# Routing and experts in one stage, and a norm's shift and scale spread by TensorE

### What is the reference?

```python
def modulation(cond, w, b):
    m = jax.nn.silu(cond) @ w + b
    return jnp.split(m[..., None, :], MOD_CHUNKS, axis=-1)

def modulate(h, shift, scale):
    return h * (1 + scale) + shift
...
        sh1, sc1, gt1, sh2, sc2, gt2 = modulation(c, ada_w[l], ada_b[l])
        h = modulate(rms_norm(x, norm1_g[l]), sh1, sc1)
...
def moe(xf, router_w, router_b, w1, w3, w2, sw1, sw3, sw2):
    scores = jax.nn.sigmoid((xf @ router_w).astype(jnp.float32))
    _, idx = lax.top_k(scores + router_b.astype(jnp.float32), TOP_K)
    g = jnp.take_along_axis(scores, idx, axis=-1)
    g = g / (jnp.sum(g, axis=-1, keepdims=True) + 1e-20) * ROUTED_SCALE
    return routed_experts(xf, idx, g.astype(xf.dtype), w1, w3, w2) + swiglu(xf, sw1, sw3, sw2)
```

### What does the change do?

The routing stage now goes straight on into the experts' work on each engine, so that the list has 13 stages. Only where one engine needs what another one left does it wait: TensorE for the last copy out of the shared expert's banks, VectorE for the last stores of the shared expert's output, SyncE for the last shared product. In the modulation stage of layer 0, TensorE multiplies the rows of shift and scale by a column of the identity that is broadcast, which puts row 0 on all partitions; ScalarE and VectorE copy the result to SBUF. Row 1 still goes through DRAM. A drain is added after every second meeting.

```diff
         eng.wait_ge(self.stage_done, 5 * n)
+        if n % 2 == 0:
+            eng.drain()
...
         for s in range(4):
-            act.dma_start(m.modrow[L, :, s * BANK:(s + 1) * BANK],
-                          self.bank_row(self.ROW_AT)[32 * s:32 * s + 2, :]).then_inc(self.stored, 16)
-        act.wait_ge(self.stored, 64)
+            act.dma_start(m.modrow[L, 1:2, s * BANK:(s + 1) * BANK],
+                          self.bank_row(self.ROW_AT)[32 * s + 1:32 * s + 2, :]).then_inc(self.norm.mods, 16)
+        act.wait_ge(self.spread, 1)
+        self.nc.scalar.copy(m.bc[:, 0:D], m.ps[:, 3 * BANK:5 * BANK])
...
+        pe.wait_ge(self.ready, 1)
+        for pair in ((2, 3), (0, 1)):
+            for s in pair:
+                last = te.matmul(m.bank(1 + s), m.ident[:, 32 * s:32 * s + 1].broadcast_to([P, P]),
+                                 self.bank_row(self.ROW_AT), start=True, stop=True)
+            last.then_inc(self.spread, 1)
...
+        dve.wait_ge(self.spread, 2)
+        v.tensor_copy(m.bc[:, D:2 * D], m.ps[:, BANK:3 * BANK])
...
             if t == 1:
+                if L == 0:
+                    sp.wait_ge(self.mods, 64)
                 self.load_rows(sp, 1, self.mods_ctx)
...
-        self.load_rows(act, 0, self.mods)
+        if self.layer:
+            self.load_rows(act, 0, self.mods)
...
-        dve.wait_ge(self.mods, 16 * (3 if self.layer else 2))
+        if self.layer:
+            dve.wait_ge(self.mods, 48)
...
-        for i in range(2):
-            sp.wait_ge(self.ys[i], 8 * n)
-        sp.wait_ge(self.table, 16)
+        sp.wait_ge(self.down, n)
+        self.experts.sync(sp)
...
         self.experts.first_rows(pool)
+        self.experts.pool(pool)
...
+        pe.wait_ge(self.regs_in, 16)
+        self.experts.pe(pe, self.y_sb, n)
...
         y_out(n - 1)
+        self.experts.act(act)
...
         self.experts.first_lists(dve)
-
+        dve.wait_ge(self.regs_in, 16)
+        for i in range(2):
+            dve.wait_ge(self.ys[i], 8 * n)
+        self.experts.dve(dve)
...
-            if not first:
+            if first:
+                pe.wait_ge(banks_read, count)
+            else:
                 turn_h(b - 1)
...
-                  Route(m, 0, NT, experts[0]), experts[0],
+                  Route(m, 0, NT, experts[0]),
...
-                  Route(m, 1, LT, experts[1]), experts[1], output][:upto]
+                  Route(m, 1, LT, experts[1]), output][:upto]
```

More of the change, by code:

```diff
@@ L284 @@
     COLS = 4 * BANK
-    BIAS_AT, GAIN_AT, ROW_AT = 6 * KT * P, 6 * KT * P + BANK, 6 * KT * P + 2 * BANK
+    BIAS_AT, GAIN_AT, ROW_AT = 6 * KT * P, 6 * KT * P + BANK, 19 * BANK
     def __init__(self, m, layer, norm):
         super().__init__(m)
-        self.product, self.rows, self.biased, self.ready, self.stored = self.signals("mod", "product rows biased ready stored")
+        self.product, self.rows, self.biased, self.ready, self.spread = self.signals("mod", "product rows biased ready spread")
         self.layer, self.norm = layer, norm
@@ L1517, in __init__ @@
         self.layer, self.n, self.experts = layer, tiles, experts
+        self.mine += experts.mine
     def gt(self, at, n):
@@ L1943, in pool, with pe @@
         settle(pool, self.pool_settled)
-    def pe(self, pe):
+    def pe(self, pe, banks_read, count):
         m, te = self.m, self.nc.tensor
```

### Where does the old version spend its time?

How to read it: one execution, slowest core, us unless ns; L and a number is a source line. 1 busy time by engine, 2 the same in 40 slices (tenths; PEclk the granted TensorE clock), 3 DMA queues, 4 the chain that set the end, 5 groups by cost and what they waited for, 6 DMA issues and landing times. The chain is left out here.

```text
span 3124.3 us, 44477 instructions
## 1 busy us (share of the span) xinstructions
PE 2837.9 (91%) x12367; PEld 1229.0 (39%) x12368; DVE 1118.1 (36%) x1820; ACT 1184.6 (38%) x1332; POOL 976.4 (31%) x951
## 2 busy tenths in 40 slices
PE   3999989987999999999958998889889999999995
PEld 1445544443333333333315544445433333333332
DVE  1311215532333333333326633745612333333332
ACT  1211002212555555555532102742125555555550
POOL 1100010045455555445520000100065555545550
PEclk7999999998999999999988999999899999999997
DMA  8430356416988987999685102013168899999985
GB/s 336 182 142 1 120 199 239 182 64 250 310 288 298 327 318 249 380 366 323 184 289 210 38 1 58 1 62 141 49 223 292 294 363 355 366 382 365 362 310 182
DMA packets 152915, 710.65 MB, mean 227 GB/s; under 512 B 38438, under 2 KB 39746, under 8 KB 96132
## 3 DMA queue, kind: packets, MB, share of 16 engines
q1 hardware_dynamic: 91348, 539.96, 43.7%
q0 software_dynamic: 58160, 157.64, 19.1%
q10 hardware_dynamic: 3328, 12.08, 1.1%
HBM read 623.60 MB, written 121.52 MB: 238 GB/s over the span
## 5 line engine op out<-in xcount | busy, mean ns | idle before, releaser
L1950 PE MATMUL ps<-arena,bc 128*64 x2224 | 987.5, 597 | 41.9 <-issue 29.8
L1951 PE MATMUL ps<-ht,bc 128*64 128x512 f32 x2224 | 987.7, 597 | 0.0
L1909 POOL DMA_INDIRECT bc<-h,kv x580 | 585.5, 1010 | 223.7 <-issue 178.4
L2008 ACT COPY ht<-arena 128x2048 f32 x282 | 521.9, 1897 | 155.2 <-issue 89.8
L1950 PE MATMUL ps<-arena,st 128*64 x1112 | 511.7, 604 | 26.6 <-issue 18.9
L1950 PEld LDWEIGHTS ps<-arena,bc 128*64 128x64 f32 x2224 | 295.7, 138 | 604.3 <-issue 601.7
L1951 PE MATMUL ps<-ht,st 128*64 128x512 f32 x1112 | 511.7, 604 | 0.0
L1951 PEld LDWEIGHTS ps<-ht,bc 128*64 128x64 f32 x2224 | 295.7, 138 | 0.0
L2039 DVE STREAM_TRANSPOSE bc<-bc 128x1024 f32<-128x1024 f32 x141 | 290.2, 2058 | 10.4 <-DMA bc<-h,kv 9.1
L1950 PEld LDWEIGHTS ps<-arena,st 128*64 128x64 f32 x1112 | 154.6, 140 | 348.1 <-issue 348.1
L2022 ACT COPY ht<-arena 128x2048 f32 x139 | 264.2, 1901 | 42.7 <-DMA arena<-exp_w_down 37.8
(11 more groups left out here) (255 smaller groups left out, 2981.7 us busy)
## 6 DMA issues: line engine op xcount, KB each, us to landing
arena<-exp_w_gate SPq DMA_DIRECT2D x128, 1024.0 KB, 9.3
arena<-exp_w_up SPq DMA_DIRECT2D x128, 1024.0 KB, 15.9
arena<-exp_w_down SPq DMA_DIRECT2D x128, 1024.0 KB, 17.0
arena<-ada_w POOLq DMA_DIRECT2D x40, 1024.0 KB, 8.0
xres<-st SPq DMA_DIRECT2D x28, 512.0 KB, 3.5
arena<-y SPq DMA_DIRECT2D x28, 512.0 KB, 4.8
y<-gt SPq DMA_DIRECT2D x20, 512.0 KB, 5.9
bc<-h,kv POOLq DMA_INDIRECT x580
```

The source lines that it names most:

```text
L1909: g.indirect_dma_start(out=self.rows(parity)[:, c * 256:(c + 1) * 256], out_offset=None, in_=h2, in_offset=bass.IndirectOffsetOnAxis(ap=m. ...
L1950: te.matmul(out[0:UNIT], lhs[:, 0:UNIT], first, start=start, stop=stop)
L1951: return te.matmul(out[UNIT:P], lhs[:, UNIT:P], second, start=start, stop=stop)
L2008: a.copy(held[:, k], ring[:, k]).then_inc(self.held_gu, 1)
```

### How long did it take before?

| | before |
|---|---|
| median of 3 runs | 3126.18 us (3118.84 to 3129.6) |
| the profiled execution | 3126.06 us, span 3124.3 us |
| PE busy | 2837.9 us, 91% of the span |
| DVE, ACT, POOL busy | 1118.1, 1184.6, 976.4 us |
| L1950 and L1951, experts' gate and up products (bc), PE busy | 987.5 and 987.7 us, which overlap |
| idle of PE ahead of these L1950 | 41.9 us, of which "issue" 29.8 us |

### What was predicted before the run?

TensorE, busy for 91% of the span, was taken as the bound, so only its idling could be won: 3126 - 11 (start) - 22 (both borders) = 3093 us, 8 times in 10 between 3079 and 3109 us.

### Faster or slower?

Change in run time: -0.65%.

The changed kernel took 3103.2 us (median of 5 runs, 3100.4 to 3107.48), beside 3120.18 us before (5 runs, 3114.25 to 3129.6): a ratio of 0.9935, 95% interval 0.9919 to 0.9951. So it is faster by 0.65%, about 20 us; the medians alone lie 17.0 us apart. The spans of the two profiled executions lie further apart, 3124.3 and 3099.9 us, because the one of before was slower than its median and the one of after a little faster than its own.

What follows compares the result with a forecast made beforehand.

Steps and rivals of the forecast that it cites:

- The borders: Two borders between routing and experts: TensorE starts some 0.3 us after the transposition of the first rows, winning 9.9 and 8.9 us.
- The clock at the borders: First products after each border: with 5 us of idling instead of 14 to 15 the clock may stay up, 0 to 3 us each.
- The start: First product of layer 0's projection: starts between 55 and 62 us instead of 70.70 us; 11 us taken as gain.
- the 38 us forecast: Start of the kernel: four small products and two PSUM copies put shift and scale on all partitions near 38 us.
- the sum of bytes divided by 342 GB/s: Transfers ahead of the first product: 18.2 MB, 53 us at that rate; context rows and a further chunk add 6 us.
- Nothing later should take this back: After the borders: the weight stream starts as much earlier, so the 22 us taken for both should stay won.
- The size of the whole: Whole kernel: 3126 us less 11 us at the start and 22 us at the borders, 3093 us.
- The way to the other side: Experts' loop: longer code costs each of 139 blocks 0.35 us more, 49 us in all, giving 3142 us; slower had chance 0.03.

### Why was the prediction right in direction and too large in size?

The main cause of the gain: at the end of routing all engines met, and the meeting waited for GpSimd's drain, 12.37 us long in layer 0. It ended 6.5 us after the last of the other engines, SyncE, had arrived (5.8 us in layer 1). Joined, the experts' first product no longer waits for the meeting and starts 0.33 us after the transposition of its rows instead of 10.2 us (0.32 instead of 9.2 us in layer 1). Joining the stages alone made the kernel faster by 0.54% (0.38 to 0.71). Leaving out only GpSimd's drain in the two meetings, all stages kept, made it faster by 0.57% (0.4 to 0.73) and brought TensorE's start from 10.2 to 3.64 us behind the transposition. Spreading shift and scale by TensorE alone gave 0.23% (0.1 to 0.35).

Point by point:

- **The borders, 9.9 and 8.9 us: right.** The first product came 9.86 and 8.84 us closer to the transposition. The prediction read the gap between the two, and needed no knowledge of what filled it; that it was mostly GpSimd's drain came out only afterwards.
- **The clock at the borders, put at 0 to 3 us for each, 3.2 us in the sum (22 us for both were taken): too much, 0.1 and 0.9 us.** Up to the end of the first block 9.95 and 9.73 us were won, hardly more than the gaps. With 5.07 us of idling the first products still took 1.11 and 1.06 us, as after 15 us; in layer 0 seven products ran above 0.59 us, before and after. In layer 1 four did instead of six, but seven with the stages joined alone, where that border gave 8.39 us: the 0.9 us is no sure part of the gain. That the idling is the reason for the slow products was shown by filling it: then they took 0.59 us. The Trainium skill puts it so in "TensorE: Matmul & The Clock Gate", Part 1 (The HAM clock gate): "the default state is throttled, and activity releases the throttle"; the trace agrees, with 1.06 us after the idle stretch and 0.59 us after the filled one.
- **The start, 11 us with the first product between 55 and 62 us: 8.0 us, at 62.69 us.** Shift and scale stood on all partitions at 36.42 us, near the 38 us forecast. That most of the time won in VectorE's first step, 19.4 us, would be lost to the transfers was right; how they lose it was not. The step that failed is the sum of bytes divided by 342 GB/s, with the context rows and a further chunk added as 6 us. What set the start is the order of transfers: GpSimd asks for the weight chunks only when the norm stage begins, and the first product comes 24.1 us after that request in the kernel before and 25.0 us after it in the changed one. The 8.0 us won are the 8.9 us by which the stage begins sooner, less 0.9 us. With the 1 MB of context rows taken out of this stretch the product came 24.0 us after the request, 1.0 us sooner. What held it were eight broadcast rows of bias and gain, 1 MB that the sum did not count, ahead of the second chunk in GpSimd's queue; during their stretch the DMA engines, 90% busy or more, moved 198 to 231 GB/s. With them asked for later the first product started at 54.12 us. Then the third tile's load was late, so that its product came only 0.6 us sooner than in the changed kernel. The Trainium skill, "DMA: Bandwidth & Descriptors", under "Two DMAs through the same engine are not ordered", says that within one queue of an engine descriptors start in order; the move of the rows agrees, as the second chunk was there at 59.06 us with the rows ahead of it and at 50.63 us without.
- **"Nothing later should take this back" (said of the time won at the borders): not quite.** After the start and the borders the profiled span lost 3.3 us net. The largest piece, 5.0 us from the last block of layer 0 to the next norm, is mostly not the change's: it took 40.6 us in the profile of before, but 44.6 us with the spread alone and 44.9 us with only GpSimd's drain left out, where that stage is as before, and more than 44 us in every other run. About 1.2 us is a cost that only moved: SyncE now clears 42 semaphores behind the experts (1608.9 to 1611.3 us) where it cleared 23 (1624.1 to 1625.3 us), and the 19 of routing are among them.
- **The size of the whole.** 33 us were predicted and 17 us lie between the medians. Of the 16 us between, 3 are the start, 2.3 the borders, 3.3 the later losses, and 7.4 lie between the two profiled executions and the medians: the profile of before was 5.9 us above the median of its kernel, that of after 1.5 us below. That last part is no step of the prediction: the kernel before had a median of 3120.18 us in five runs and of 3127.69 us in nine others, so that the gain itself is known to some us only. The measured time is inside the range, but the gain, 17 us by the medians and 20 us by the ratio, is only some half of the one forecast.
- **The way to the other side, a loop of the experts slower by 0.35 us for each block, 49 us in all:** it did not happen. From first to last block the loops took 1.0 and 2.4 us less.

Still open: why GpSimd's drain lasts 5.6 us beyond its last gather (4.6 us in layer 1), when the rows of that gather were there 1.8 us after it in the run without the drain; and how much of the spread of the experts' loops (814.69 to 822.74 us in layer 0 over all runs, for the same work) is chance.

### What carries over to other kernels?

Where all engines meet, look at the sequencers' own records and find who comes last and why: here an engine that had asked for its last gather held four others for 6.5 us by draining behind its gathers, and for TensorE's wait the profile named only "issue". A start that is won ahead of full DMA queues is worth only what the transfers behind it allow. Find out when the needed transfer is asked for, write down every transfer that stands ahead of it in its own queue, small rows too, and then the next one that will be late. Count times from the start of their stage before two runs are compared: a stage that started 2.5 us later hid a gain of 1.0 us here. Read one profile's short or long piece against several runs before it is put down to a change.

### What did the runs show of the hardware that was not expected?

- GpSimd's drain behind eight indirect gathers took 12.37 us in layer 0 and 11.36 us in layer 1; it ended 5.6 and 4.6 us after the last gather's record.
- While eight broadcast rows, 1 MB in all, were under way, the DMA engines were 90% busy or more and moved 198 to 231 GB/s, half of the 381 to 448 GB/s in the same slices without them.
- After 5 us of idling TensorE's clock was at its low level of 1.2 GHz, as after 15 us (granted clock 0.50, products of 1.06 us instead of 0.59), and in a run where the clock had been kept up it fell in the second block behind waits of 0.94 and 1.97 us.
- Clears of semaphores on SyncE follow each other every 0.06 us or so (42 in 2.4 us, 19 in 1.0 us).
